# A hybrid decoder step on eight cores: four key slabs in two parts, the halo factor on ScalarE, and more additions of two normalisations on GpSimd

**Trace summary.** How to read it: one execution, slowest core, us unless ns; L and a number is a source line. 1 busy time by engine, 2 the same in 40 slices (tenths; PEclk the granted TensorE clock), 3 DMA queues, 4 the chain that set the end, 5 groups by cost and what they waited for, 6 DMA issues and landing times.

```text
span 259.1 us, 5427 instructions; the slowest of 8 cores (257.9 to 259.1 us)
## 1 busy us (share of the span) xinstructions
PE 246.9 (95%) x2033; PEld 227.7 (88%) x2033; DVE 206.8 (80%) x449; ACT 154.3 (60%) x303; POOL 43.7 (17%) x75
## 2 busy tenths in 40 slices
PE   8699999999999999999999999999999999999970
PEld 8599998888778988997679999999999999999970
DVE  0169999997885999878756897999779799998624
ACT  2011160554699854986584459778877886666414
POOL 0000000000150303500131572121120100330310
PEclk9999999999999999999999999999999999999997
DMA  7999999965999997549999956895999999996002
GB/s 156 282 350 314 344 332 324 307 182 164 262 313 317 333 331 257 175 155 281 272 293 303 317 183 183 229 315 171 273 324 325 336 334 337 333 295 209 3 0 84
DMA packets 18809, 66.70 MB, mean 257 GB/s; under 512 B 2104, under 2 KB 3128, under 8 KB 18400
## 3 DMA queue, kind: packets, MB, share of 16 engines
q1 hardware_dynamic: 18640, 66.05, 81.7%
q10 hardware_dynamic: 144, 0.32, 0.3%
HBM read 65.37 MB, written 0.99 MB: 256 GB/s over the span
## 4 chain that ended last, share of the span: by engine, by line
PE 86%; DVE 4%; DMA 4%; issue 1%; SPq 1%; ACT 1%; ACTq 0%; DVEq 0%
PE bank L547 29%; PE bank L551 14%; PE bank L484 11%; PE bank L473 7%; PE bank L575 7%; DMA ring<-slabs_in 4%; PE bank L499 2%; PE bank L501 2%; PE bank L500 2%; PE bank L733 2%; PE bank L657 2%; DVE w_low L1241 2%; PE bank L711 1%; PE bank L777 1%; PE bank L601 1%; PE bank L758 1%
## 5 line engine op out<-in xcount | busy, mean ns | idle before, releaser
L1241 DVE SCALAR_TENSOR_TENSOR w_low<-ring,w_high 128x1024 f16<-128x1024 f32 x58 | 70.8, 1245 | 7.8 <-ACT w_high L903 7.2
L903 ACT ACTIVATE w_high<-ring 128x1024 fp32r<-128x1024 f32 x66 | 67.6, 1051 | 13.4 <-DMA ring<-slabs_in 12.0
L547 PE MATMUL bank<-hidden,w_high 128*128 128x264 f32 x256 | 35.7, 290 | 0.0
L547 PE MATMUL bank<-tokens_b,w_high 128*128 128x264 f32 x216 | 34.3, 297 | 0.4 <-DVE tokens_b L1441 0.4
L547 PEld LDWEIGHTS bank<-hidden,w_high 128*128 128x128 f32 x256 | 32.3, 189 | 0.0
L1286 DVE SCALAR_TENSOR_TENSOR conv_sum<-conv_in,par,conv_sum 128x128 f32<-128x128 f32 x105 | 29.9, 348 | 0.0
L547 PEld LDWEIGHTS bank<-tokens_b,w_high 128*128 128x128 f32 x216 | 28.5, 189 | 0.7 <-issue 0.5
L484 PE MATMUL bank<-mem,ring 128*128 128x256 f32 x128 | 27.8, 379 | 0.0
L484 PEld LDWEIGHTS bank<-mem,ring 128*128 128x128 f32 x128 | 24.3, 190 | 3.3
L473 PE MATMUL bank<-first_in,ring 128*128 128x162 f32 (+1 forms) x160 | 21.8, 296 | 1.2 <-DMA ring<-slabs_in 1.2
L473 PEld LDWEIGHTS bank<-first_in,ring 128*128 128x128 f32 x160 | 21.3, 189 | 1.7 <-DMA ring<-slabs_in 1.7
(11 more groups left out here) (172 smaller groups left out, 444.6 us busy)
## 6 DMA issues: line engine op xcount, KB each, us to landing
ring<-slabs_in SPq DMA_DIRECT2D x94, 512.0 KB, 11.5
kT<-slabs_in SPq DMA_DIRECT2D x8, 512.0 KB, 8.6
v<-slabs_in SPq DMA_DIRECT2D x8, 512.0 KB, 10.8
late_slabs<-slabs_in SPq DMA_DIRECT2D x4, 512.0 KB, 7.2
first_in<-first_rows_in SPq DMA_DIRECT2D x3, 418.0 KB, 6.8
mem<-memT_in SPq DMA_DIRECT2D x1, 1024.0 KB, 20.1
sample_k<-dec_k_in SPq DMA_DIRECT2D x1, 1024.0 KB, 9.7
sample_v<-dec_v_in SPq DMA_DIRECT2D x1, 1024.0 KB, 7.7
```

The source lines that it names most:

```text
L547: return pe.matmul(ps(name)[:, 0:2 * T], block_of(high_slot(n), k % NB), t[0][:, k].rearrange("p s n -> p (s n)"), start=start, stop=stop)
L903: act.activation(high_slot(n), slab_at(n), ACT.Copy, scale=1.0 if n in VALUES else UP).then_inc(sem("w_high_done"), 1)
L1241: stt(low_slot(n), slab_at(n), UP, high_slot(n).bitcast(f32), ALU.mult, ALU.subtract)\
```

**Timings so far.**

| what | value |
|---|---|
| measured time | 261.05 us (260.79 to 261.08, 3 runs) |
| the profiled execution | 261.1 us, span 259.1 us |
| TensorE busy | 246.9 us (95%) |
| VectorE busy | 206.8 us (80%) |
| ScalarE busy | 154.3 us (60%) |
| GpSimd busy | 43.7 us (17%) |
| slab queue | 66.05 MB, 81.7% of 16 engines' span |
| granted TensorE clock | 0.990 to 0.995 of full on the eight cores |

**Reference program.**

```python
h = x @ w_in + b_in; a, g, p = split(h)
u = a * sigmoid(g)                                   # GLU
o_conv = silu(group_norm(depthwise_conv31(u) + conv_b))
delta = trailing_mean_2_4_8_16(p) - p
o_pool = einsum(delta, pool_w) * pool_scale
x = LN1(alpha * x + concat(o_conv, o_pool) @ w_out)
k, v = mem @ xk_w, mem @ xv_w                         # 256 memory rows
x = LN2(alpha * x + softmax(x @ xq_w @ k^T / 16) @ v @ xo_w)
x = LN3(alpha * x + relu(x @ w1 + b1)**2 @ w2 + b2)
# also returned: k, v, the last 30 rows of u, the last 15 rows of p
```

**Modification.**

- Key slabs K4 to K7 are split like the value slabs (no scaling), into high and low; their products take the split memory rows. The splits' slots and their order on ScalarE and VectorE are set anew, and a ring slot of such a slab is free once its low part is made.
- A value slab's low products come after all of its high ones; the first value slab stands ahead of the group mean (GM) instead of behind it.
- The parameters come in two transfers, 140 or so columns first and the rest behind one more slab. The factor that clears the halo moves from VectorE (after the gate's product, and on the pool input) to ScalarE (on the gate, and on the pool input).
- The states go out from SyncE's queue instead of ScalarE's.
- GpSimd adds the first squares of LN1 as well. In LN3 it also adds rows 4 to 6 into one block and squares 4 to 6 onto the first sum, so that TensorE takes two products for the shift and two for the squares.

```diff
-VALUES = [n for n in KV if SLABS[n][0] == "V"]
-SPLIT = [n for n in range(N_IN, NSLAB) if n not in PLAIN and SLABS[n][0] != "K"]
-SCALED = [n for n in SPLIT if n not in VALUES]
+FIRST_SPLIT_KEY = 4
+UNSCALED = [n for n in KV if n >= S_OF[f"K{FIRST_SPLIT_KEY}"]]
+SPLIT = [n for n in range(N_IN, NSLAB) if n not in PLAIN and (n not in KV or n in UNSCALED)]
+SCALED = [n for n in SPLIT if n not in UNSCALED]
...
-SQUARES_BY_POOL = 2, 3
+SQUARES_BY_POOL = 1, 2, 3
+ALL_BUT_LAST_BY_POOL = 3,
...
+        once(par[:, 0:FIRST_PAR], params[:, 0:FIRST_PAR], "first_params_in")
         load(WITH_X)
-        once(par[:], params, "params_in")
-        for n in range(WITH_X + 1, N_IN):
+        load(WITH_X + 1)
+        once(par[:, FIRST_PAR:], params[:, FIRST_PAR:], "params_in")
+        for n in range(WITH_X + 2, N_IN):
             load(n)
...
+        sp.wait_ge(sem("states_gathered"), 5)
+        once(states_out, states[:], "states_sent")
...
+            if n in UNSCALED:
+                pe.wait_ge(*high_done(n))
+                for h in range(2):
+                    if h:
+                        pe.wait_ge(sem("mem_low"), 2)
+                    for k in range(NB):
+                        pe.matmul(ps(name)[:, 0:NMEM], block_of(high_slot(n), k), memr[:, k, h], start=k + h == 0, stop=False)
+                pe.wait_ge(*low_done(n))
+                for k in range(NB):
+                    ins = pe.matmul(ps(name)[:, 0:NMEM], block_of(low_slot(n), k), memr[:, k, 0], start=False, stop=k == NB - 1)
+            else:
...
+        v_slab(0, 0)
         pe.wait_ge(sem("consts_in"), 48)
...
-        pe.wait_ge(sem("mem_low"), 2)
-        v_slab(0, 0)
         v_slab(0, 1)
...
+        def ln_shift_of_sum(n, name):
+
+            begin(f"D{n}")
+            pe.wait_ge(sem(f"ln{n}_late_rows_added"), NB - 2 - FIRST_BLOCKS)
+            pe.matmul(ps(f"D{n}")[:, 0:T], inv_d, late_rows, start=True, stop=False)
+            pe.wait_ge(*freed(f"{name}{NB - 1}"))
+            end(f"D{n}", pe.matmul(ps(f"D{n}")[:, 0:T], inv_d, z[:, NB - 1], start=False, stop=True))
...
-            if n == 3:
-                ln_shift(n, name, 4, 5)
-                ln_variance(n, (4,))
             last()
             if filler:
                 filler()
-            if n not in SQUARES_BY_POOL:
-                ln_variance(n, range(FIRST_BLOCKS))
-            for j in range(5 if n == 3 else FIRST_BLOCKS, NB):
+            if n in ALL_BUT_LAST_BY_POOL:
+                ln_shift_of_sum(n, name)
+                ln_variance(n, (0, NB - 1))
+                return
+            for j in range(FIRST_BLOCKS, NB):
...
-            act.activation(gate[:, i % 2], ps(f"g{i}")[:, 0:TX], ACT.Sigmoid, bias=col("b_in", CB + i)).then_inc(*read(f"g{i}"))
+            act.activation(gate[:, i % 2], ps(f"g{i}")[:, 0:TX], ACT.Sigmoid, bias=col("b_in", CB + i)).then_inc(sem("gate_done"), 1)
+            act.wait_ge(sem("gate_done"), i + 1)
+            act.activation(gate[:, i % 2, 0:CTX], gate[:, i % 2, 0:CTX], ACT.Copy, scale=col("halo")).then_inc(*read(f"g{i}"))
...
-            split_high((0, 0, 1, 2, 2, 1, 1, 1)[j])
+            split_high((0, 2, 2, 2, 1, 1, 1, 2)[j])
...
+        def add_late(n, name):
+
+            for j in range(FIRST_BLOCKS, NB - 1):
+                if j > FIRST_BLOCKS:
+                    pool.wait_ge(*freed(f"{name}{j}"))
+                    if j > FIRST_BLOCKS + 1:
+                        pool.wait_ge(sem(f"ln{n}_late_rows_added"), j - FIRST_BLOCKS - 1)
+                    pool.tensor_tensor(late_rows, late_rows if j > FIRST_BLOCKS + 1 else z[:, FIRST_BLOCKS], z[:, j], ALU.add)\
+                        .then_inc(sem(f"ln{n}_late_rows_added"), 1)
...
+                pool.tensor_tensor(squares[:, 0], squares[:, 0], squares[:, j], ALU.add).then_inc(sem(f"ln{n}_late_squares_added"), 1)
...
-            ts(u[:, i, 0:CTX], u[:, i, 0:CTX], col("halo"), None, ALU.mult).then_inc(sem("halo_cleared"), 1)
...
-        taps(len(TAP_ORDER))
         for h in range(2):
             dve.wait_ge(sem("mem_high"), h + 1)
...
+        for lows_of_keys, more_taps in ((2, 10), (1, 10), (1, len(TAP_ORDER))):
+            split_low(lows_of_keys)
+            taps(more_taps)
         split_low(3)
...
-        for kind in (SCALED, VALUES, SCALED, VALUES, SCALED, SCALED):
+        for kind in (SCALED, SCALED, UNSCALED):
             split_low(of=kind)
         dve.wait_ge(*freed("GV"))
         dve.reciprocal(rstd[0:GROUPS_OF_CONV], rstd[0:GROUPS_OF_CONV]).then_inc(sem("gn_rstd"), 1)
+        split_low(of=UNSCALED)
+        split_low(of=SCALED)
```

More of the change, by code:

```diff
@@ L90 @@
 MORE_SPLITS = 3
-FIRST_TURN = 13
-SPLIT_SLOT = [i % (SPLITS + 2) for i in range(FIRST_TURN)]
-SPLIT_SLOT += [(8, 5, 6, 7, 0, 1, 2, 3, 4)[(i - FIRST_TURN) % (SPLITS + MORE_SPLITS)] for i in range(FIRST_TURN, len(SPLIT))]
+SPLIT_SLOT = [0, 1, 2, 3, 4, 5, 0, 1, 2, 3, 6, 7, 4, 5, 0, 1, 2]
+FIRST_TURN = len(SPLIT_SLOT)
+SPLIT_SLOT += [(8, 3, 6, 7, 4, 5, 0, 1, 2)[(i - FIRST_TURN) % (SPLITS + MORE_SPLITS)] for i in range(FIRST_TURN, len(SPLIT))]
 LAST_BY_DVE = 2
@@ L126 @@
 GROUPS = [("W0", 7)] + turns([f"{kind}{i}" for kind, i in IN_ORDER] + [f"K{j}" for j in range(NB)])
-GROUPS += turns(["GM", "GMs", "V00", "V01", "PM0", "PM1", "GV", "GB0", "GB1", "V10", "V11"], (6, 7, 4, 5, 0, 1, 2, 3, 2, 6, 7))
+GROUPS += turns(["V00", "V01", "GM", "GMs", "PM0", "PM1", "GV", "GB0", "GB1", "V10", "V11"], (4, 5, 6, 7, 0, 1, 2, 3, 2, 6, 7))
 GROUPS += turns(["E0", "E1", "E2", "E3", "E4", "E5", "E6", "M1", "E7", "R1", "D1"], range(6))
@@ L155 @@
 _at = 0
-for _name, _n in (("conv_w", CB * TAPS), ("b_in", 12), ("conv_b", 4), ("gn_g", 4), ("gn_b", 4), ("pool_scale", 4),
+for _name, _n in (("conv_w", CB * TAPS), ("b_in", 12), ("conv_b", 4), ("halo", 1), ("gn_g", 4), ("gn_b", 4), ("pool_scale", 4),
                   ("ln1_g", 8), ("ln1_b", 8), ("ln2_g", 8), ("ln2_b", 8), ("ln3_g", 8), ("ln3_b", 8),
-                  ("b1", 32), ("b2", 8), ("ramp", 4 * 16), ("eps", 1), ("halo", 1)):
+                  ("b1", 32), ("b2", 8), ("ramp", 4 * 16), ("eps", 1)):
     COLS[_name] = _at
@@ L161 @@
 NPAR = _at
+FIRST_PAR = COLS["gn_g"]
 STATES = {}
@@ L228, in decoder_step @@
     half = at("half", [P, 4, T], f32)
+    late_rows = half[:, 3]
     full_h = at("full_h", [P, 4, T], f32)
@@ L313, in low_done @@
     def low_done(n):
-        if n in VALUES:
-            return sem("v_low_done"), VALUES.index(n) + 1
+        if n in UNSCALED:
+            return sem("unscaled_low_done"), UNSCALED.index(n) + 1
         return sem("w_low_done"), SCALED.index(n) + 1
@@ L337, in low_slot @@
     def low_slot(n):
-        if n in VALUES:
-            return v_low[:, VALUES.index(n) % V_LOWS, :]
+        if n in UNSCALED:
+            return v_low[:, UNSCALED.index(n) % V_LOWS, :]
         slot = SPLIT_SLOT[SPLIT.index(n)]
@@ L480, in _ @@
             n = S_OF[name]
-            pe.wait_ge(*arrived(n))
             begin(name)
-            for k in range(NB):
-                ins = pe.matmul(ps(name)[:, 0:NMEM], block_of(slab_at(n), k), mem[:, k], start=k == 0, stop=k == NB - 1)
+            if n in UNSCALED:
+                pe.wait_ge(*high_done(n))
[8 more added lines that the diff above has]
+            else:
+                pe.wait_ge(*arrived(n))
+                for k in range(NB):
+                    ins = pe.matmul(ps(name)[:, 0:NMEM], block_of(slab_at(n), k), mem[:, k], start=k == 0, stop=k == NB - 1)
             end(name, ins)
@@ L489, in v_slab @@
             n = S_OF[f"V{part}.{i}"]
-            pe.wait_ge(*low_done(n))
+            pe.wait_ge(*high_done(n))
             for m in range(MB):
@@ L497, in v_slab @@
                     high, low = (memr[:, k, h, m * P:(m + 1) * P] for h in range(2))
[L498 to L501, removed]
+                    weights = high_slot(n)[:, kk * 512:kk * 512 + 512]
+                    pe.matmul(ps(name), high, weights, start=k == 0, stop=False)
+                    pe.matmul(ps(name), low, weights, start=False, stop=False)
+            pe.wait_ge(*low_done(n))
+            for m in range(MB):
+                name = f"V{part}{m}"
+                for kk in range(2):
+                    k = 2 * i + kk
+                    ins = pe.matmul(ps(name), memr[:, k, 0, m * P:(m + 1) * P], low_slot(n)[:, kk * 512:kk * 512 + 512],
+                                    start=False, stop=k == NB - 1)
                 if i == NB // 2 - 1:
@@ L654, in ln_variance @@
                     pe.wait_ge(sem(f"ln{n}_squares_added"), 2)
+                    if n in ALL_BUT_LAST_BY_POOL:
+                        pe.wait_ge(sem(f"ln{n}_late_squares_added"), NB - 1 - FIRST_BLOCKS)
                 else:
@@ L684, in ln_statistics @@
                 filler()
-            if n not in SQUARES_BY_POOL:
-                ln_variance(n, range(FIRST_BLOCKS))
-            for j in range(5 if n == 3 else FIRST_BLOCKS, NB):
+            if n in ALL_BUT_LAST_BY_POOL:
+                ln_shift_of_sum(n, name)
```

(65 more changed lines are left out.)

**After the run.** Change in run time: -1.0%.

| | before | after |
|---|---|---|
| measured time, median | 261.03 us (260.79 to 261.08, 4 runs) | 258.10 us (258.05 to 258.74, 4 runs) |
| ratio | | 0.990, 95% interval 0.9886 to 0.9913 |
| the profiled execution's span | 259.1 us | 256.3 us |
| TensorE busy, weight loads busy | 246.9, 227.7 us | 241.9, 224.3 us |
| VectorE, ScalarE, GpSimd busy | 206.8, 154.3, 43.7 us | 210.6, 159.3, 52.8 us |

The kernel became 2.9 us faster; 3.3 us were forecast. The slowest core of the profile after is core 1, that of before was core 4.

The account below looks back on a forecast made before the run. TensorE was taken to bound the kernel almost throughout, with VectorE nearly as full up to 63 us. Gains of 2.1 us up to the output projection, 0.6 and 0.6 us took 261.05 to 257.7 us, range 256.2 to 259.6 us.

Parts of the forecast that it names:

- A split key slab takes about 2.85 us instead of 3.45 us: Key projection on TensorE: 24 fast passes replace a slab's plain float32 passes; four slabs give back 2.4 us.
- VectorE, with 4.6 us more to do, is relieved by about 2 us, and TensorE stands 0.8 us for the first value slab's low part: Before the output projection: taps 1 us sooner, halo products save 1 us, four key lows cost 4.6 us; 2.1 us remain.
- The way to the other side that the forecast named: VectorE's longer queue delays group statistics, output projection and first normalisation: 3.5 us lost, 261.8 us; slower had chance 0.07.
- The first normalisation gives 0.6 us: First normalisation: TensorE loses three of four square products, 6 passes of 0.11 us, for 0.6 us.
- Nothing is lost behind it: Behind the first normalisation: the forecast's sum of 3.3 us holds no loss there.
- The third normalisation gives 0.6 us, ahead of the last block and behind it: Third normalisation: ten passes fewer, 1.1 us, about 0.6 us of it counting; GpSimd's five additions fit beside the last block's products.
- The start gives 0.5 us: TensorE's wait for a slab until 15.60 us: some 180 KB of parameters now come behind it, about 0.5 us less.

**Why the prediction was right, and where it was not.**

The forecast was 257.7 us; 258.1 us were measured, a gain of 2.9 us for 3.3 us. The main cause is the one forecast: four of the eight key slabs, used in a high and a low part, need 24 passes of 0.12 us each instead of 16 of 0.22 us, on an engine that was busy for 95% of the span, and VectorE was relieved enough to feed them. Both are needed. With all keys whole again and everything else kept, the kernel took 260.5 us; with the keys split but the parameters in one transfer and the halo factor back on VectorE, it took 259.94 us, and the stretch from the first key to the output projection was 46.15 us, nearly the 46.34 us of the kernel before, against 43.54 us after.

- *A split key slab takes about 2.85 us instead of 3.45 us.* Right: 11.36 us for four, 2.84 us each, and with whole keys the stretch to the output projection was 2.5 us longer.
- *VectorE, with 4.6 us more to do, is relieved by about 2 us, and TensorE stands 0.8 us for the first value slab's low part.* This term was mis-sized. VectorE's relief was 3.7 us between the slowest cores of the two profiles (the value lows began 0.9 us later behind 4.6 us of new work) and 3.1 us by the medians; with the relief taken away the value lows began 2.5 us later. On the slowest core of the profile TensorE did not stand at all, and two of the eight cores lost 0.4 us in this stretch. The price is real but lies on an edge: in runs of kernels with the same front part up to five cores waited 0.3 to 0.7 us there, and with the relief taken away core 1 waited 1.21 us there and 0.69 us for the memory's low part. Another 0.3 us had no term: with all keys whole the stretch from the first key to the output projection was 46.03 us, not 46.34 us, the wait of 0.2 us for the reciprocal of the group statistics was gone, and with the old order at the group statistics TensorE waited 0.8 us for it. So the output projection started 3.07 us earlier, not 2.1 us. The way to the other side that the forecast named, an output projection held up by late group statistics, did not come: TensorE did not wait between the group mean and the output projection.
- *The first normalisation gives 0.6 us.* Right: 0.71 us, and with its squares back on TensorE the stretch was 0.70 us longer.
- *Nothing is lost behind it.* This step was missing, and it is what the sum overrated. From the first query product to the sample's scores it takes 17.0 us instead of 15.9 us, so 1.1 us go. On every core VectorE has made 22 low parts ahead of the first query product in the kernel before and 19 in the changed one, and 26 by the sample's scores in both: three low parts, about 3.5 us of its work, have moved behind the first normalisation's tokens, where TensorE's first scores wait for VectorE. The loss did not go with any one of the other parts of the change: it was 1.1 us with all keys whole as well, where VectorE waited 5.9 to 7.4 us for the group mean, 1.0 us with the first normalisation's squares back on TensorE, and 1.0 us with the old order at the group statistics. What all these runs share is the new order of VectorE's low parts (19 ahead of the first query product), and the first value slab's products ahead of the group mean, which was not undone by itself. Splitting one query slab earlier moved TensorE's wait from the low products to the first score (0.98 us); putting the first two queries ahead of two low parts as well moved it on to the second score (0.85 us), and 257.99 us were measured, not told apart from 258.1 us. That the order of the low parts is the cause is argued from this and not shown: in no run were all three low parts back in their place, or was VectorE's work less, and whether there is room for them is open, as VectorE is idle for 1.9 us between the first product of the output projection and that of the queries (core 1).
- *The third normalisation gives 0.6 us, ahead of the last block and behind it.* Half right, mis-sized by what lies behind the last block: the four passes ahead of the last block gave 0.44 us. Those behind it gave nothing (2.14 us from the last product to the reciprocal, 2.07 us with the old form), since the chain there goes through VectorE's two sums of the last row, one shift product and one or two square products, and the other products had run beside those sums. GpSimd's five additions were done by 243.2 us, 2.9 us ahead of the last product, as forecast.
- *The start gives 0.5 us.* The first key product came 0.45 us earlier by the median, but as early with the old transfers, and single cores differ by 0.8 us within one execution. Whether the transfers give it stays open.

The two large errors cancel, 1.0 us too little ahead of the output projection and 1.1 us of loss not seen, so that the forecast came within 0.4 us is in part luck. The median over the cores of the span fell by 3.2 us (258.75 to 255.55 us), that of the slowest core, which is what counts, by 2.8 us (259.1 to 256.3 us).

The Trainium skill (Perfetto Trace Analysis, Optimization Strategy) says that a kernel can have several regimes with different most-contended engines. This case's traces agree: over the whole span VectorE is busy for 82% and TensorE for 94%, but in the 8.9 us from the first query product to the first score of the changed kernel VectorE is busy for 8.37 us and TensorE for 7.95 us, while before the change it was 6.49 and 7.87 us of 7.9 us, and that is where the gain was given back. The Trainium skill (VectorE: DVE Perf Modes, Mode 2×_2P) says that a float32 operation with two tensor operands can't have the mode that uses both read ports for one tensor, while one with a single tensor operand can. The trace agrees: VectorE took 0.71 us for 1056 columns with one tensor operand and 1.22 us for 1024 columns of a low part, which has two.

**What to carry to other kernels.**

Passes removed from the fullest engine are worth their full price only as long as the next engine's results come in time. Count what that engine has finished at each shared event, before and after (here 22 and 19 low parts at the first query product): busy time over a long stretch, 42.3 and 42.4 us here, does not show that work was put off to the place where it is waited for. A change that moves work onto a helper (here 4.6 us of low parts) should bring its relief along, and each should be undone alone to see what it pays by itself. Behind the last block, count the dependent steps and not the products: those that run beside another engine's step were already free.

**What the runs showed beyond that.**

- Reordering VectorE's queue moved a wait of TensorE of 0.6 to 1.0 us to the next consumer twice, from the low products to the first score and on to the second, without a change of time beyond the runs' spread.
- Where TensorE does not wait, stretches repeat within 0.05 us from core to core (22.72 to 22.73 us from the output projection to the first query product), while the first key product differs by 0.8 us between the cores of one execution and by 1.9 us in another (33.32 to 35.19 us). A term of 0.5 us at the start can't be told from one profile.
